# Five gate units of the second scan as full-precision products instead of split ones, and the activations' halves made later

**Profiler page.** The page is one execution under the profiler, slowest core; times in us unless marked ns, Lnnn a source line. Parts: engine busy times, 40 slices in busy tenths (PEclk is TensorE's granted clock), DMA queues, the critical chain, the costliest instruction groups (busy, mean ns, idle before and its releaser), DMA issues.

```text
span 2199.1 us, 48418 instructions
## 1 busy us (share of the span) xinstructions
PE 2006.0 (91%) x20926; PEld 1719.9 (78%) x20926; DVE 1246.4 (57%) x2133; ACT 918.3 (42%) x1085; POOL 30.8 (1%) x61
## 2 busy tenths in 40 slices
PE   8999999999999999999999999999999677776775
PEld 7998859889999989988599989999787543433333
DVE  5887768488677558887694796775342200000001
ACT  5555545574555455546465645653412100000001
POOL 0000000000000000000000000000000000000000
PEclk9999999999999999999999999999999888888888
DMA  6564343535455545553434444555574799999996
GB/s 228 178 216 174 126 150 137 199 128 192 166 180 197 196 159 187 198 186 134 154 135 163 163 174 172 181 183 194 211 307 174 312 421 422 422 422 422 422 422 266
DMA packets 71499, 498.84 MB, mean 227 GB/s; under 512 B 8384, under 2 KB 8512, under 8 KB 12976
## 3 DMA queue, kind: packets, MB, share of 16 engines
q1 hardware_dynamic: 66384, 480.75, 57.3%
q0 software_dynamic: 4384, 14.75, 2.0%
q10 hardware_dynamic: 576, 1.05, 0.2%
HBM read 495.37 MB, written 1.15 MB: 226 GB/s over the span
## 4 chain that ended last, share of the span: by engine, by line
PE 67%; DMA 14%; DVE 8%; ACT 5%; SPq 4%; issue 2%; DVEq 0%; ACTq 0%
PE bank L923 27%; PE bank L928 13%; DMA ring<-stream 10%; DMA arena<-stream 4%; SPq L762 3%; PE bank L1165 3%; PE bank L933 3%; PE bank L911 2%; PE bank L868 2%; PE bank L856 2%; PE bank L959 2%; PE bank L1420 1%; PE bank L916 1%; PE bank L1268 1%; PE bank L1141 1%
## 5 line engine op out<-in xcount | busy, mean ns | idle before, releaser
L2380 DVE TENSOR_TENSOR ring_r<-ring,weights_and_u_split 128x2048 fp32r<-128x2048 f32 x88 | 201.5, 2292 | 94.1 <-ACT weights_and_u_split L1789 90.4
L928 PE MATMUL bank<-weights_and_u_split,ring_r 128*128 128x256 f32 x1880 | 246.3, 283 | 0.0
L2715 DVE COPY arena<-bank 128x128 f32<-128x128 f32 x32 | 9.3, 292 | 401.7 <-PE bank L1438 401.7
L928 PEld LDWEIGHTS bank<-weights_and_u_split,ring_r 128*128 128x128 f32 x1880 | 234.8, 192 | 0.0
L923 PE MATMUL bank<-weights_and_u_split,hidden_and_weights_high 128*128 128x256 f32 x1664 | 211.5, 284 | 0.0
L923 PEld LDWEIGHTS bank<-weights_and_u_split,hidden_and_weights_high 128*128 128x128 f32 x1664 | 203.6, 192 | 5.0 <-issue 4.3
L1789 ACT ACTIVATE weights_and_u_split<-ring 128x2048 fp32r<-128x2048 f32 x88 | 167.7, 1908 | 76.6 <-DMA ring<-stream 41.8
L2380 DVE TENSOR_TENSOR ring_r<-ring,hidden_and_weights_high 128x2048 fp32r<-128x2048 f32 x64 | 146.2, 2288 | 33.9 <-ACT hidden_and_weights_high L1789 33.8
L1420 PE MATMUL bank<-ring,arena 128*32 128x256 f32 x1008 | 88.5, 484 | 60.9 <-DMA ring<-stream 60.3
L1981 DVE SCALAR_TENSOR_TENSOR arena<-bank,par,arena 128x255 f32<-128x255 f32 (+1 forms) x272 | 111.3, 476 | 49.8 <-ACT arena L1592 49.8
L1420 PE MATMUL bank<-arena 128*32 128x256 f32 x1040 | 77.9, 424 | 54.0 <-DMA arena<-stream 52.2
(11 more groups left out here) (413 smaller groups left out, 3706.0 us busy)
## 6 DMA issues: line engine op xcount, KB each, us to landing
ring<-stream SPq DMA_DIRECT2D x328, 1024.0 KB, 4.9
arena<-stream SPq DMA_DIRECT2D x128, 1024.0 KB, 26.2
arena<-rows_scratch POOLq DMA_DIRECT2D x48, 256.0 KB, 4.5
h<-x_d ACTq DMA_DIRECT2D x4, 256.0 KB, 5.4
out<-arena SPq DMA_DIRECT2D x2, 512.0 KB, 2.6
con<-con_d SPq DMA_DIRECT2D x1, 976.5 KB, 13.9
arena<-con_d POOLq DMA_DIRECT2D x1, 848.0 KB, 7.1
par<-par_d POOLq DMA_DIRECT2D x2, 422.0 KB, 4.9
```

The costliest lines, as they stand in the source:

```text
L928: mm = pe.matmul(bank[:, c * S:(c + 1) * S], wlo[k][:, c * P:(c + 1) * P], yhi[k] if xhi is None else xhi[:, k, :], start=False, stop=(end ...
L2380: tt(scan_high_or_low(k, ring_r[:, POS[k] % RING, :]), scan_high_or_low(k, w), high(k).bitcast(F32), ALU.subtract)\
```

**Old kernel.**

| | before |
|---|---|
| median of 3 runs | 2198.85 us (2198.74 to 2200.18) |
| the profiled execution | 2201.08 us, span 2199.1 us |
| granted TensorE clock, mean | 0.96 |
| PE busy | 2006.0 us, 91% |
| DVE busy | 1246.4 us, 57% |
| ACT busy | 918.3 us, 42% |
| L2380, splits into `weights_and_u_split` | 88, 2292 ns each |
| L2380, splits into `hidden_and_weights_high` | 64, 2288 ns each |
| L1789, high halves into `weights_and_u_split` | 88, 1908 ns each |
| L933, full products with `u` | 512 matmuls, 381 ns each |

**Reference program.**

```python
for l in range(2):                       # DEPTH = 2, x is 256 x 1024, float32
    u = _rmsnorm(h, norm_mix_g[l])
    (s_z, s_xbc, s_dt, g_q, g_f, g_i, g_g, m_q, m_k, m_v, m_i, m_f, m_o,
     gates) = _split(u @ w_in[l], IN_SIZES)
    y_ssd = _ssd_branch(s_z, s_xbc, s_dt, ...)      # first scan
    y_hg = _hgrn2_branch(g_q, g_f, g_i, g_g, ...)   # second scan
    y_ml = _mlstm_branch(m_q, m_k, m_v, m_i, m_f, m_o, ...)   # sigmoid(m_o)
    gate = jax.nn.sigmoid(gates.reshape(n_b, n_s, 3, 1024))
    merged = (gate[:, :, 0] * (y_ssd @ w_br_ssd[l])
              + gate[:, :, 1] * (y_hg @ w_br_hg[l])
              + gate[:, :, 2] * (y_ml @ w_br_ml[l]))
    h = h + merged @ w_out[l]
    ...                                  # FFN and a gated term
return second_block(_rmsnorm(h, final_norm_g), ...)    # attention, pooling, experts
```

**Modification.** The four `mo` units and the first `gs` unit leave the list of split units, and are full products of the unit as it landed with the unsplit `u`. `gs`+2 is then the first split unit of the scan. The high half of `u` is made in step 14 instead of 10, its low half in step 17 instead of 12, after the first `gs` unit. The same list serves both layers.

```diff
-SCAN = [n for n, kind in enumerate(KINDS) if kind in ("mo", "gs")] + [OF["gh"], OF["gh"] + 1]
+SCAN = [n for n, kind in enumerate(KINDS) if kind == "gs"][1:] + [OF["gh"], OF["gh"] + 1]
...
-        WSCAN = (HF, 122, HF, 122, HF, HF, HF, HF, 42, 0)
+        WSCAN = (HF, HF, HF, 42, 0)
...
         for i in range(2, 24):
             if i in (17, 19, 21):
                 sched.append(("hi", gs + i - 15))
             elif i == 23:
                 sched.append(("hi", gh))
-            elif 11 <= i <= 15:
-                sched.append(("hi", mo + i - 11 if i < 15 else gs))
-            if i == 12:
+            if i == 17:
                 sched.append(("u_low", 0))
             sched.append(("products", mq + i))
...
-            elif 11 <= i <= 15:
-                sched.append(("lo", mo + i - 11 if i < 15 else gs))
-            if i == 10:
+            if i == 14:
                 sched.append(("u_high", 0))
             sched.append(("read", mq + i))
...
-            FIRST = {EARLY[0]: 0, OF["mo"]: 1, MID[0]: 2, ...
-            LOWS = {EARLY[0]: 1, OF["mo"]: 2, MID[0]: 2, ...
+            FIRST = {EARLY[0]: 0, OF["gs"] + 2: 1, MID[0]: 2, ...
+            LOWS = {EARLY[0]: 1, OF["gs"] + 2: 2, MID[0]: 2, ...
...
                 elif kind == "u_low":
-                    dve.wait_ge(unit_done.sem, unit_done.at(lay, POS[last("mv")] + 1))
+                    dve.wait_ge(unit_done.sem, unit_done.at(lay, POS[OF["gs"]] + 1))
```

More of the change, by code:

```diff
@@ L601, in program @@
                   ("hclamp", 0), ("hsilu", 0), ("read", mq + 1), ("hgK", 0), ("hlog", 0), ("ssd_log", 0)]
-        gh, gs, mo = OF["gh"], OF["gs"], OF["mo"]
+        gh, gs = OF["gh"], OF["gs"]
         for i in range(2, 24):
@@ L804, in _ @@
             LATE = {OF["bm"]: 4, OF["out"]: 6, OF["pleg"]: 6}
-            FIRST = {EARLY[0]: 0, OF["mo"]: 1, MID[0]: 2, OF["bh"]: 3, OF["bm"]: 4, OF["out"]: 5, OF["up"]: 6, OF["pleg"]: 7}
-            LOWS = {EARLY[0]: 1, OF["mo"]: 2, MID[0]: 2, OF["bh"]: 3, OF["bm"]: 4, OF["out"]: 5, OF["up"]: 6, OF["pleg"]: 7}
+            FIRST = {EARLY[0]: 0, OF["gs"] + 2: 1, MID[0]: 2, OF["bh"]: 3, OF["bm"]: 4, OF["out"]: 5, OF["up"]: 6, OF["pleg"]: 7}
+            LOWS = {EARLY[0]: 1, OF["gs"] + 2: 2, MID[0]: 2, OF["bh"]: 3, OF["bm"]: 4, OF["out"]: 5, OF["up"]: 6, OF["pleg"]: 7}
             def unit(lay, n):
```

**Forecast.** The prediction took VectorE to bound the five steps before and TensorE after: 38.8 us against 34.5 us, 4.4 us more in each layer, 8.8 us in all, giving 2207.6 us, with a range of 2204.5 to 2211.

**Effect.** The edit hardly moved the run time (+0.39%).

| | before | after |
|---|---|---|
| median of 7 runs | 2198.74 us (2192.67 to 2201.36) | 2206.07 us (2204.06 to 2209.16) |
| the profiled execution | 2201.08 us, span 2199.1 us | 2204.06 us, span 2202.2 us |
| PE busy | 2006.0 us | 2015.2 us |
| DVE busy | 1246.4 us | 1225.5 us |
| ACT busy | 918.3 us | 900.2 us |

The ratio after to before is 1.0039, 95% interval 1.0022 to 1.0056: the kernel is slower by some 5 to 12 us. VectorE and ScalarE have 21 and 18 us less to do, TensorE 9 us more.

What follows compares the result with a forecast made beforehand.

Steps and rivals of the forecast that it cites:

- bound by VectorE and not by TensorE in these steps: Steps 12 to 16 of the second scan, before the change: VectorE's operands and splits set 7.40 us a step.
- A step was said to cost 7.8 us after: Steps 12 to 16 after: full product 7.10 us plus small products about 0.7 us; five steps 38.8 us against 34.5 us.
- VectorE's share: Steps 12 to 16 after: without the split of 2.17 us, VectorE needs about 5.2 us a step.
- the price of the later halves of `u`: Step 17: the low half's 2.50 us hides under a 7.10 us full product, losing at most a few tenths of a microsecond.
- The way to a faster kernel: Steps 12 to 16: full products hidden, 6.6 us a step, about 2196 us; chance of faster by over 0.2%: 0.03.
- The shift: Behind step 16 the chain is TensorE's again, and later waits for transfers move with the added time, 8.8 us in all.
- The forecast sum of 8.8 us for both layers: Steps 12 to 16: five TensorE-paced steps add 4.4 us in each layer, 8.8 us in all.

**Why the prediction was right, and where it was not.**

The change is slower because TensorE needs more time for a full product than for a split one, and TensorE, not VectorE, then sets the pace of the steps. With one VectorE instruction of 1.14 us left out of each step in both kernels, the five steps of the output gate and the first gate unit took 33.0 us with split products and 38.8 us with full ones: 5.8 us more TensorE work a layer, for 1.5 us of VectorE's bound that fell away. To this comes 1.5 us a layer of a new wait behind the steps, where VectorE has the low half of `u` and a split to make one behind the other. In sum 5.8 - 1.5 + 1.5 = 5.8 us a layer, and the trace shows 5.86 and 5.85 us from the first of these products to the second full product behind them.

- The kernel before was said to be bound by VectorE and not by TensorE in these steps, at 7.40 us a step from the second step on. That held in part. VectorE's own work did take 7.40 us a step, and with one VectorE instruction of 1.14 us left out of every step the five steps fell from 34.47 us to 32.99 us. But TensorE's own work was 6.64 us a step, and the trace before has TensorE waiting for VectorE at the end of the last two steps only (0.64 and 0.69 us). The forecast took the 34.47 us as measured, so this did not touch its sum.
- A step was said to cost 7.8 us after, set by TensorE, and the five steps 38.8 us in place of 34.5 us. Measured: 7.79 us and 38.80 us. VectorE's share came to 7.79 - 2.48 (its idle time) = 5.31 us a step, where 5.2 was said. Leaving the same VectorE instruction out of the changed kernel left them at 38.78 us. In the chains of waits, a full product behind small products takes 7.10 us, a split one 5.94 us. The Trainium skill, "FP8 and Floating Point Precision", section "TensorE Precision Notes", says that a true FP32 product makes four passes through the array. By that, an estimate for a full product against three single-pass products is 4/3 = 1.33; the trace has 6.91 us against 5.75 us where no small product stands before, or 1.20, so the rule has the right direction and the measurement decides the size.
- The step that failed was the price of the later halves of `u`: they were to be free, with at most a few tenths of a microsecond lost. The low half takes VectorE 2.50 us in the step in which it also splits the next gate unit (2.28 us), and it can't begin before TensorE is done with the last full product of the unsplit `u`, for which VectorE idles 1.79 us. TensorE then waits 1.38 us for the operands of the scan in the first layer and 1.37 us in the second. The prediction counted VectorE's work against the product of that step only; the debt came due one step later. With that split made one step earlier, where VectorE idled 2.48 us, the wait was gone and the stretch was 1.49 us shorter in each layer (54.04 us against 55.53 us).
- The way to a faster kernel was full products that run under other work at no cost to the chain. It did not come: each of the five stands on the chain, with 6.91 us for the first and 7.10 us for the others.
- The shift was to pass through the later transfers unchanged. In the profiled executions it did not quite: the stretches give 11.7 us, and the second block began 8.0 us later (its first small products at 1604.97 us, against 1596.94 us). Most of the rest is TensorE's granted clock, which was at its lower level for 3.4 us less (by the sum in the last section) and at which the change did not aim. At the final norm the kernel was still 7.7 us late (2191.14 against 2183.42 us); there its 16 matmuls took 3.7 us in place of 8.4 us, again by the clock, and so the spans of the two profiled executions differ by 3.1 us only.
- The forecast sum of 8.8 us for both layers lacked the 3.0 us of the new wait; the medians differ by 7.3 us, with an interval of about 5 to 12 us that holds both 8.8 and 11.7. The time of 2206.07 us thus came out 1.5 us from the forecast of 2207.6 us, closer than the sum of the stretches was. That closeness is in part luck: in the profiled executions the term that was left out and the clock have opposite signs.

**What to carry to other kernels.**

Before moving work off an engine that the chain names, work out what the next engine needs for the step, and look in that engine's timeline for where it really waits. Here VectorE's 7.40 us stood over TensorE's 6.64 us, but TensorE waited in two of the five steps only; so lightening VectorE was worth 1.5 us a layer and not 5 x 0.76 = 3.8 us, and the exchange put TensorE at 7.79 us a step. When an item of work is moved later, add up all that its engine has to do until the next thing that others wait for, over two or three steps and not one. And an item that lands in a loaded step (2.50 us beside 2.28 us) can be helped by moving the other one into the idle time of the step before, as was done here with the split: it gave 1.49 us a layer back.

**What the runs showed that was not expected.**

TensorE's clock moved the profiled executions by amounts of the same order as the change itself. The windows of the kernel before, behind an operand wait ahead of the gate steps and at the final norm (window, length, PE, PEld, DVE, ACT and POOL busy, granted clock, DMA share, GB/s):

```profile
295.00:300.00 5.00, 4.93 (x36) 3.26 (x37) 4.17 (x7) 0.44 (x1) 0.00 (x0) 0.50 0.27 115
...
2183.00:2192.00 9.00, 7.35 (x16) 5.17 (x16) 1.23 (x4) 1.74 (x4) 0.00 (x0) 0.50 0.01 2
```

and of the kernel after, at the final norm:

```profile
2191.00:2195.00 4.00, 3.72 (x16) 2.96 (x16) 0.92 (x3) 1.38 (x4) 0.00 (x0) 1.00 0.02 4
```

The 16 matmuls of the final norm, timeline of before and then of after:

```profile
2183.42 2.07 PE L959 MATMUL bank<-arena,con 128*128 128x256 f32 x4 [2.70 <-ACT arena L1816]
2186.53 5.28 PE L959 MATMUL bank<-arena,con 128*128 128x256 f32 x12 [1.03 <-issue]
```

```profile
2191.14 3.72 PE L955 MATMUL bank<-arena,con 128*128 128x256 f32 x16 [2.72 <-ACT arena L1812]
```

After an idle time of 2.70 us the same 16 matmuls ran at the lower level (0.50, or 1.2 GHz) and took from 2183.42 to 2191.81 us, 8.4 us with a gap of 1.03 us in them; after one of 2.72 us they ran at the full 2.4 GHz and took 3.7 us. The same idle time gave either clock. The Trainium skill, "TensorE: Matmul & The Clock Gate", section "What's actually happening", says that the throttled clock is the default and activity releases it; the two places shown at 0.50 agree, since both stand behind a wait of TensorE (2.70 us, and 2.63 us ahead of 295 us); that the same wait can also leave the clock at 1.00 is this case's measurement.

What the lower clock takes can be summed over the trace as (1 - granted clock) x length. From 16 to 1604 us, read in pieces of 2 us, that is 15.4 us before, 12.0 us after, 8.5 us with the split behind the five units made one step earlier, and 10.3 us with only the four output-gate units as full products. With these differences (-3.4, -6.9, -5.1 us) the growth, in both layers, of the stretch from the first of the full products to the second full product behind the five units (11.7, 8.7, 8.7 us) gives 8.3, 1.8 and 3.6 us; the first small products of the second block did start 8.0, 1.8 and 3.6 us later than before. So between the profiled executions the two terms account for the shift up to the second block. That may also be why the kernel with the split made earlier measured only 1 to 5 us above before while its stretches say 8.7 us; that is not shown, since one execution of each kernel was profiled and the times are medians of many. The mean granted clock of every execution doesn't settle it: it averages 0.9590 for the changed kernel, 0.9604 with the split made earlier, 0.9599 with four full products and 0.9595 for the kernel before beside these two, but it takes in the second block, where the same sum is 72 to 79 us in the profiled executions and where TensorE waits mostly for transfers. Whether the timing of a kernel draws fewer such stretches in its mean execution stays open.
